# Three later RMS norms: rows turned without their scale at the end of the block that makes them, inverse roots spread over a row and multiplied in behind the turning

## The chip, the cores and the metric

One core of a Trainium2 chip runs the whole program. The metric is the device time of one execution in microseconds (us), taken as the median of several runs. The core's engines run side by side, each through its own list of instructions in order, and wait for each other through semaphores: PE (TensorE, matrix products and transposes into the accumulators `ps`), PEld (PE's loading of the stationary operand), DVE (VectorE), ACT (ScalarE), POOL (GpSimd) and SP, which starts transfers.

## What is computed

Two transformer-like layers on 256 tokens of width 1024, in float32. Four RMS norms with a gain over the width stand in it; the change touches the last three of them (norms 2, 3 and 4 below):

```
x  = x + gate1 * (mix @ w_out)                       # first layer, end of its mixer
h2 = rms_norm(x, norm2_gain) * (1 + scale2) + shift2 # norm 2
x  = x + gate2 * peer(h2, ...)                       # starts with h2 @ w_query
h  = rms_norm(x, norm1_gain_2)                       # norm 3
proj = h @ w_in_2
...
x  = x + mixed @ w_o_2
h2 = rms_norm(x, norm2_gain_2)                       # norm 4
gate, up = split(h2 @ w_ffn_in_2)
x  = x + (silu(gate) * up) @ w_ffn_out_2

def rms_norm(x, gain):   # per token
    return x * rsqrt(mean(x * x) + 1e-6) * gain
```

## The kernel before

Every large product runs as three passes of split operands: a float32 operand is written as a high part (a rounded copy, type fp32r) and a low part (operand minus high part), and PE adds high x high, high x low and low x high. Weights arrive in a ring by DMA and are cut into units of 128x512. For each unit ACT makes the high part (`split_hi`, L286, a CAST of 128x512), then DVE the low part (`split_lo`, L291, a TENSOR_TENSOR of 128x512), then PE runs the unit's products (L301). There are four buffers for split units, so ACT may cast unit n+4 only when PE has finished unit n.

The program is a row of blocks. Between two blocks stands a barrier: each engine drains, and none goes on before all have. Tokens are kept as rows, `x[:, tt, :]`, with 128 tokens on the partitions and tt = 0 or 1. A product needs the left operand with the width on the partitions, so PE must turn x (transpose it): 16 transposes of 128x128 into four accumulator banks. Bank space is named by k, the width's eighth: `bank(k)` is 128 x 256, all 256 tokens.

A norm lies across a barrier. At the end of the block that makes x (`rows_stage` for w_out and w_o, and the expert block for norm 3), DVE adds each half of x (the semaphore `s_xsum` tells of it), ACT squares and sums each half (L493) and takes the square root of both (L495). Behind the barrier class `Norm` goes on. `inverse`: DVE takes the reciprocal of the two roots per partition (L515) and scales the rows of half 0 (L517); `other_row`: ACT scales the rows of half 1 (L521); `turn`: PE turns all 16 tiles (L377). Then, for q = 0 to 3, `hi(q)` on ACT makes the high parts of k = 2q and 2q+1 from the banks, with the gain as a per-partition scale (L534), and `lo(q)` on DVE makes the low parts. Norms 3 and 4 have no shift, and `lo` is one instruction for each k (L543, bank x gain - high). Norm 2 has a shift, and `lo` is two for each k (L548 writes `full` = bank x scale + shift, L552 subtracts).

The order of work on ACT and DVE in this stretch is written out by hand:

```
def norm_his(act, norm, seg, early=1):
    split_hi(unit 0); norm.other_row(act)
    for q in range(4):
        norm.hi(act, q)
        if q + 1 < 4: split_hi(unit q + 1)
def norm_los(dve, norm, seg, early=1):
    norm.inverse(dve); split_lo(unit 0)
    for q in range(4):
        norm.lo(dve, q)
        if q + 1 < 4: split_lo(unit q + 1)
```

(The two are shortened here to what they do.) Units 4, 5, ... follow behind. PE's first group of products uses one unit for each k: unit k needs the low part of k (`await_k`) and the low part of the weights (`await_unit`). So unit 4 stands behind all four rounds on ACT and on DVE. The four first units' casts wait for no product of this block.

Of the kernel before, what the change touches and what calls it, by code (L numbers as in the profile page):

```python
# [16 lines left out]
F32 = mybir.dt.float32  # L17
F32R = mybir.dt.float32r
U32 = mybir.dt.uint32
ALU = mybir.AluOpType  # L20
ACT = mybir.ActivationFunctionType
# [123 lines left out]
def build(nc, A, out):  # L145
    with ExitStack() as ctx:
# [354 lines left out]
        class Norm:  # L501
# [53 lines left out]
            def await_k(self, pe, k):  # L555

                pe.wait_ge(self.s_lo, k + 1)

        class FirstNorm(Norm):

# [949 lines left out]
                        dve.scalar_tensor_tensor(out=v, in0=v, scalar=tiny[:, 16 + 4 * tt + hd:17 + 4 * tt + hd], in1=z,  # L1510
                                                 op0=ALU.mult, op1=ALU.mult)

        def rows_stage(tag, seg, chunks, upto, left, dve_part, turn=None, act_after=None, first=None, last=None, beside=None):

            s_steps, s_rows = sem(f"{tag}_steps"), sem(f"{tag}_rows_done")
            units = UPC * chunks
            n0, g0 = seg
            with nc.Block() as block:  # L1520
                @block.sync
                def _(sp):
                    st.issue(sp, upto)
                    if last:
                        last(sp)

                @block.tensor
                def _(pe):
                    def half(i, tt):

                        k, c = divmod(i, 2)
                        return three(pe, ps[:, 2 * tt + c, :], [a[:, k, tt * P:(tt + 1) * P] for a in left],
                                     [w[(g0 + i) % BUFFERS] for w in (w_hi, w_lo)], k == 0, k == units // 2 - 1)

                    if turn:
                        turn.turn(pe)
                    for i in range(units - 4):
                        if turn and i % 2 == 0:
                            turn.await_k(pe, i // 2)
                        await_unit(pe, g0 + i, 0)  # L1540
                        if i == 0 and first:
                            pe.wait_ge(s_steps, TT)
                        half(i, 0)
                        half(i, 1).then_inc(unit_used, 1)
                    for i in range(units - 4, units):
                        if turn and i % 2 == 0:
                            turn.await_k(pe, i // 2)
                        await_unit(pe, g0 + i, 0)
                        mm = half(i, 0)
                    mm.then_inc(s_rows, 1)  # L1550
                    for i in range(units - 4, units):
                        half(i, 1).then_inc(unit_used, 1)

                @block.scalar
                def _(act):
                    if turn:
                        norm_his(act, turn, seg)
                    for i in range(AHEAD if turn else 0, units):
                        split_hi(act, n0 + i // UPC, g0 + i, i % UPC, 0)
                    if act_after:  # L1560
                        act_after(act)

                @block.vector
                def _(dve):
                    step = Steps(dve, s_steps)
                    if first:
                        first(dve, step)
                    if turn:
                        norm_los(dve, turn, seg)
                    for i in range(AHEAD if turn else 0, units):  # L1570
                        split_lo(dve, n0 + i // UPC, g0 + i, i % UPC, 0)
                        if beside:
                            beside(dve, i)
                    for tt in range(TT):
                        if tt == 0:
                            dve.wait_ge(s_rows, 1)
                        else:
                            dve.wait_ge(unit_used, used_value(g0 + units - 1))
                        dve_part(dve, step, tt)
# [17 lines left out]


        s_cols = sem("mods_added")

        def mods_beside_rows(dve, i):
            if i in (5, 7, 9):
# [5 lines left out]
            elif i == 13:  # L1608
# [4 lines left out]
                                         op0=ALU.add, op1=ALU.mult)  # L1613

        rows_stage("w_out", n_wout, 4, n_query[0] + SLOTS, (x_hi, x_lo), add_mix, Turn("mix1", mix), sum_roots,
                   beside=mods_beside_rows)


        first_sems = retired()
# [26 lines left out]
            sem("query_" + n) for n in (  # L1646
                "params", "rows_act", "rows_dve", "squares", "std", "normed", "keys_transposed", "keysT", "transposed",
                "qT_dve", "qT_act", "scores", "scores_dve", "scores_act", "steps"))
        norm2 = Norm("norm2", h, x, norm_scale, norm_shift, at(O_P1, KT, S))
        with nc.Block() as block:  # L1650
            @block.gpsimd
            def _(pool):
# [134 lines left out]
        x_back = at(O_R + TT * D, TT, D)  # L1787
        got = [at(o, 1024) for o in (O_ONE, O_ST)]
        UG = P // 4
        expert_sems = retired()  # L1790
        a_hi, a_lo = ([atr(first, 1024)] + [atr(rest + q % 2 * 1024, 1024) for q in range(1, UG)]
                      for first, rest in ((O_ONE + 1024, O_X_HI), (O_PICKS, O_X_LO)))
        with nc.Block() as block:
# [18 lines left out]
            @block.tensor  # L1812
            def _(pe):
                def gates(b):

                    pe.wait_ge(s_o1, b + 1)
                    pe.wait_ge(s_o2, b + 1)
                    if b >= 4:
                        pe.wait_ge(s_ge, b - 3)
                    for j in range(GT):  # L1820
                        mm = pe.matmul(ps[:, 4 + b % 4, j * P:(j + 1) * P], one1[b % 2][:, j, :], one2[b % 2][:, j, :],  # L1821
                                       start=True, stop=True)
                    mm.then_inc(s_gm, 1)

                for c in range(DG):
                    if c >= 2:
                        pe.wait_ge(s_G, c - 1)
                    for k in range(KT):
                        u = KT * c + k
                        await_unit(pe, g0 + u, 0)  # L1830
                        parts = [w[(g0 + u) % BUFFERS] for w in (w_hi, w_lo)]
                        for m in range(4):
                            ms = slice(m * P, (m + 1) * P)
                            for i, (a, b) in enumerate(((0, 0), (0, 1), (1, 0))):
                                mm = pe.matmul(ps[:, c % 2 * 2 + m // 2, m % 2 * S:(m % 2 + 1) * S], parts[a][:, ms],  # L1835
                                               (x_hi, x_lo)[b][:, k, :], start=k == 0 and i == 0 and m % 2 == 0,
                                               stop=k == KT - 1 and i == 2, skip_group_check=True)
                        mm.then_inc(unit_used, 1)
                        if u == KT * GATE0 - 2:
                            pe.wait_ge(s_gn, 1)  # L1840
                            transposes(pe, [(psf[:, 2048 + (i * TT + tt) * P:2048 + (i * TT + tt + 1) * P],
                                             pickT[:, i, tt * P:(tt + 1) * P])
                                            for i in range(3) for tt in range(TT)]).then_inc(s_t, 1)
                        if u in slot_of:
                            gates(slot_of[u])

                def half(i, tt):

                    tile, c = divmod(i, 2)
                    q = tile // 4  # L1850
                    ts = slice(tile % 4 * S + tt * P, tile % 4 * S + (tt + 1) * P)
                    return three(pe, ps[:, 4 + 2 * tt + c, :], [v[q][:, ts] for v in (a_hi, a_lo)],
                                 [w[(g1 + i) % BUFFERS] for w in (w_hi, w_lo)], tile == 0, tile == P - 1)

                pe.wait_ge(s_ge, NB4)
                for i in range(2 * P - 4):
                    if i % 8 == 0:
                        pe.wait_ge(s_al, i // 8 + 1)
                    await_unit(pe, g1 + i, 0)
                    half(i, 0)  # L1860
                    half(i, 1).then_inc(unit_used, 1)
                    if i == 8 * 29:
                        pe.wait_ge(s_gate, 1)
                        transposes(pe, [(ps[0:KT, 0, 0:P], mod_cols[:, 5 * KT:6 * KT])]).then_inc(s_gt, 1)
                for i in range(2 * P - 4, 2 * P):
                    await_unit(pe, g1 + i, 0)
                    mm = half(i, 0)
                mm.then_inc(s_rows, 1)
                for i in range(2 * P - 4, 2 * P):
                    half(i, 1).then_inc(unit_used, 1)  # L1870

            @block.scalar
            def _(act):
# [211 lines left out]
        p2 = at(O_P2, TT, N_P2)  # L2085
        O_W = O_P2 + TT * N_P2

        norm3 = Norm("norm1_2", h, x, gain_cols[:, 2, :])


        HH = 8
# [687 lines left out]
                   first=mix_hg)  # L2779

        s_xsum, s_xsq = sem("x3_rows"), sem("x3_squares")

        def add_wo(dve, step, tt):

            dve.tensor_tensor(x[:, tt, :], x[:, tt, :], product_rows(tt), ALU.add).then_inc(s_xsum, 1)

        rows_stage("w_o", n_wo, 4, n_ffi[0] + SLOTS, (x_hi, x_lo), add_wo, Turn("mixed_rows", mixed), sum_roots)


        norm4 = Norm("norm2_2", h, x, gain_cols[:, 3, :])  # L2790

        ff = at(O_F, FT, S)
        ff_hi, ff_lo = (Pieces([atr(O_F + i * FT * S + t * S, min(t + 2, 4), S) for t in (0,) + tuple(range(2, FT, 4))])
# [154 lines left out]
```

## Time and profile before

| | |
|---|---|
| median of 3 runs | 1665.2 us (1664.97 to 1665.54) |
| the profiled execution | 1664.77 us, its span (first to last instruction) 1663.1 us |
| PE busy | 1583.0 us, 95% of the span |
| DVE, ACT busy | 1224.1 us (74%), 890.1 us (54%) |
| mean granted TensorE clock | 0.981 of full speed (1.00 is 2.4 GHz, 0.50 is 1.2 GHz) |

The time is that of the whole execution; 1.67 us of it lie outside the span. A row of the timeline gives start, duration, engine, line, operation, output and inputs with their shape, the number of equal instructions that were merged into it, and in brackets how long the engine had been idle and who ended that. Merged instructions overlap a little on DVE and ACT: two of 0.48 us can end 0.84 or 0.88 us after the first began.

### The profile page before, as it was taken

The numbers are of one execution on the slowest core, as the hardware profiler recorded it, in microseconds if no ns is written. First come the engines' busy times: TensorE is split into PE (matmuls) and PEld (weight loads), VectorE is DVE, ScalarE is ACT, GpSimd is POOL, SyncE is SP. The second block draws the span as 40 slices with busy tenths as digits, with TensorE's granted clock in tenths as the row PEclk, the third lists the DMA queues.
The fourth block names the chain that finished last, engine by engine and source line by source line (L and its number), as shares of the span: only waits on it lengthen the run. The fifth ranks groups of instructions, "written<-read, shape, count | busy, mean of one in ns | idle before, by whom it ended". The sixth has DMA issues, their size and how long they took to land. (4 is left out here: it accounts for less than half of the span.)

```text
span 1663.1 us, 26478 instructions
## 1 busy us (share of the span) xinstructions
PE 1583.0 (95%) x10351; PEld 1423.5 (86%) x10351; DVE 1224.1 (74%) x2475; ACT 890.1 (54%) x1506; POOL 41.8 (3%) x82
## 2 busy tenths in 40 slices
PE   5998888999999999999999999899999999989998
PEld 5977767999999999988888888797888787789997
DVE  5877765889997999966676787657886757654664
ACT  6775455554545555555555555556565646455453
POOL 0023000000000000000000000020000000000000
PEclk9999899999999999999999999999999999999999
DMA  9944353667766554567688776655443222445552
GB/s 329 369 160 130 105 168 114 215 220 239 227 205 213 154 164 144 174 227 242 240 291 286 246 248 236 223 165 164 134 147 129 98 76 102 154 150 178 187 193 102
DMA packets 111664, 313.85 MB, mean 189 GB/s; under 512 B 9440, under 2 KB 10040, under 8 KB 102072
## 3 DMA queue, kind: packets, MB, share of 16 engines
q1 hardware_dynamic: 100008, 276.95, 50.0%
q10 hardware_dynamic: 11040, 33.66, 6.0%
q8 instruction: 82, 1.34, 0.3%
q0 software_dynamic: 496, 1.59, 0.3%
q14 instruction: 38, 0.31, 0.1%
HBM read 293.28 MB, written 18.89 MB: 188 GB/s over the span
## 5 line engine op out<-in xcount | busy, mean ns | idle before, releaser
L301 PE MATMUL ps<-parts,parts 128*128 128x512 f32 (+1 forms) x4992 | 969.7, 356 | 13.7 <-DVE parts L291 11.7
L301 PEld LDWEIGHTS ps<-parts,parts 128*128 128x128 f32 x4992 | 823.0, 191 | 148.3 <-DVE parts L291 12.4
L286 ACT CAST parts<-lead 128x512 fp32r<-128x512 f32 x940 | 579.8, 620 | 622.3 <-PE ps L301 400.4
L291 DVE TENSOR_TENSOR parts<-lead,parts 128x512 fp32r<-128x512 f32 x940 | 641.0, 688 | 320.7 <-ACT parts L286 317.2
L1835 PE MATMUL ps<-parts,parts 128*128 128x256 f32 x3072 | 385.4, 285 | 4.5 <-DVE parts L291 4.5
L1835 PEld LDWEIGHTS ps<-parts,parts 128*128 128x128 f32 x3072 | 372.6, 192 | 5.5 <-DVE parts L291 5.5
L377 PE MATMUL ps<-lead,mem 128*128 128x128 f32 (+2 forms) x292 | 44.9, 316 | 39.3 <-ACT mem L521 23.3
L377 PEld LDWEIGHTS ps<-lead,mem 128*128 128x128 f32 (+2 forms) x292 | 39.6, 158 | 45.6 <-ACT mem L521 24.8
L2012 DVE TENSOR_SCALAR mem<-lead,mem 128x128 f32<-128x128 f32 x256 | 71.0, 339 | 0.0
L1821 PE MATMUL ps<-mem 128*128 128x128 f32 x512 | 67.8, 275 | 0.7 <-DVE mem L2012 0.7
L1821 PEld LDWEIGHTS ps<-mem 128*128 128x128 f32 x512 | 62.8, 192 | 1.1 <-issue 1.1
L2009 DVE TENSOR_SCALAR mem<-lead,mem 128x128 f32<-128x128 f32 x256 | 55.5, 279 | 0.0
L2019 DVE TENSOR_TENSOR mem<-mem 128x1024 f32<-128x1024 f32 x32 | 39.0, 1220 | 6.8 <-DMA mem<-act_spill 6.8
L2024 DVE TENSOR_TENSOR parts<-mem,parts 128x1024 fp32r<-128x1024 f32 x32 | 39.0, 1218 | 0.5 <-ACT parts L1895 0.5
L1899 ACT COPY mem<-ps 128x512 f32<-128x512 f32 x64 | 37.0, 579 | 0.0
L1895 ACT CAST parts<-mem 128x1024 fp32r<-128x1024 f32 x32 | 33.5, 1046 | 5.4 <-DVE mem L2019 5.4
L1878 ACT ACTIVATE mem<-ps 128x1024 f32<-128x1024 f32 x32 | 32.6, 1020 | 0.8 <-PE ps L1835 0.8
L2200 PEld LDWEIGHTS ps<-mem 128*128 128x128 f32 x256 | 29.8, 192 | 0.6
L2200 PE MATMUL ps<-mem 128*128 128x128 f32 x256 | 29.9, 275 | 0.0
L480 POOL DMA_DIRECT2D gate_rows<-mem x1 | 0.6, 577 | 883.5 <-DVE mem L2068 883.5
L1350 PEld LDWEIGHTS ps<-mem 64*64 64x64 f32 x512 | 15.8, 135 | 6.8 <-POOL mem L1335 4.0
L1350 PE MATMUL ps<-mem 64*64 64x64 f32 x512 | 17.1, 220 | 4.7 <-POOL mem L1335 2.5
(342 smaller groups left out, 983.5 us busy)
## 6 DMA issues: line engine op xcount, KB each, us to landing
lead<-in_peer_expert_down SPq DMA_DIRECT2D x64, 1024.0 KB, 5.5
lead<-in_peer_expert_up SPq DMA_DIRECT2D x64, 1024.0 KB, 6.0
lead<-in_w_in SPq DMA_DIRECT2D x50, 1024.0 KB, 5.1
lead<-in_w_ffn_in SPq DMA_DIRECT2D x22, 1024.0 KB, 5.1
act_spill<-mem ACTq DMA_DIRECT2D x32, 512.0 KB, 5.1
mem<-act_spill ACTq DMA_DIRECT2D x32, 512.0 KB, 3.5
mem<-in_w_ada SPq DMA_DIRECT2D x29, 512.0 KB, 7.0
lead<-in_w_ffn_out SPq DMA_DIRECT2D x11, 1024.0 KB, 4.9
```

The lines of the kernel that those rows point to most:

```text
L286: act.copy(w_hi[g % BUFFERS], st.words(n, u * UNIT, UNIT)).then_inc(hi_ready, 1)
L291: dve.tensor_tensor(w_lo[g % BUFFERS], st.words(n, u * UNIT, UNIT), w_hi[g % BUFFERS].bitcast(F32), ALU.subtract).then_inc(lo_ready, 1)
L301: mm = pe.matmul(o, lhs[a], rhs[b], start=start and i == 0, stop=stop and i == 2, skip_group_check=True, **kw)
L377: last = pe.transpose(o, i, ident[0:i.shape[0], 0:i.shape[0]])
L1821: mm = pe.matmul(ps[:, 4 + b % 4, j * P:(j + 1) * P], one1[b % 2][:, j, :], one2[b % 2][:, j, :], start=True, stop=True)
L1835: mm = pe.matmul(ps[:, c % 2 * 2 + m // 2, m % 2 * S:(m % 2 + 1) * S], parts[a][:, ms], (x_hi, x_lo)[b][:, k, :], start=k == 0 and i == 0 ...
L1899: act.copy(G[:, :, b * GT:(b + 1) * GT], ps[:, 4 + b % 4, :].rearrange("p (t i) -> p i t", i=P)).then_inc(s_ge, 1)
L2009: one = dve.tensor_scalar(one1[b % 2][:, j, :], iota, pick(0, b * GT + j), None, ALU.is_equal)
L2012: one = dve.tensor_scalar(one2[b % 2][:, j, :], iota, pick(1, b * GT + j), pick(2, b * GT + j), ALU.is_equal, ALU.mult)
L2019: dve.tensor_tensor(got[q % 2], got[q % 2], at(O_R + q * 1024, 1024), ALU.mult).then_inc(s_pr, 1)
L2024: dve.tensor_tensor(a_lo[q], got[q % 2], a_hi[q].bitcast(F32), ALU.subtract).then_inc(s_al, 1)
L2200: mm = pe.matmul(psf[:, 2048 + u * P:2048 + (u + 1) * P], k, q, start=True, stop=True)
```

## The change

A class `LateNorm` takes the place of `Norm` for norms 2, 3 and 4. PE turns x itself, without the inverse root, already in the block that makes x (`turn_early`, the last thing on PE's list there). Behind the barrier DVE multiplies the identity by the inverse roots (two tiles of 128x128, `diag`), PE multiplies it by a matrix of ones (one matmul of 128x256, so that every partition holds the inverse root of every token), and ACT copies that to `diag` in SBUF. Then DVE makes `full` = bank x gain x inverse root for each k, ACT the high part from `full` (plus the shift in norm 2), and DVE the low part from `full` and the high part. `norm_his` and `norm_los` are unchanged.

```diff
+        class LateNorm(Norm):
+            def turn_early(self, pe, s_src, first=1):
+                for tt in range(TT):
+                    pe.wait_ge(s_src, max(tt + 1, first))
+                    last = transposes(pe, [(psf[:, self.bank0 * 512 + (k * TT + tt) * P:self.bank0 * 512 + (k * TT + tt + 1) * P],
+                                            self.src[:, tt, k * P:(k + 1) * P]) for k in range(KT)])
+                last.then_inc(self.s_t, 1)
+            def inverse(self, dve):
+                dve.reciprocal(tiny[:, 4:6], tiny[:, 2:4]).then_inc(self.s_inv, 1)
+                dve.wait_ge(self.s_inv, 1)
+                for tt in range(TT):
+                    one = dve.tensor_scalar(self.diag[:, tt * P:(tt + 1) * P], ident, tiny[:, 4 + tt:5 + tt], None, ALU.mult)
+                one.then_inc(self.s_diag, 1)
+            def other_row(self, act):
+                act.wait_ge(self.s_spread, 1)
+                act.copy(self.diag, self.by_token).then_inc(self.s_row, 1)
+            def turn(self, pe):
+                pe.wait_ge(self.s_diag, 1)
+                pe.matmul(self.by_token, ones, self.diag, start=True, stop=True).then_inc(self.s_spread, 1)
+            def hi(self, act, q):
+                for k in (2 * q, 2 * q + 1):
+                    act.wait_ge(self.s_full, k + 1)
+                    act.activation(x_hi[:, k, :], self.full[:, k, :], ACT.Identity,
+                                   bias=0.0 if self.shift is None else self.shift[:, k:k + 1]).then_inc(self.s_hi, 1)
+            def lo(self, dve, q):
+                if q == 0:
+                    dve.wait_ge(self.s_t, 1)
+                    dve.wait_ge(self.s_row, 1)
+                for k in (2 * q, 2 * q + 1):
+                    dve.scalar_tensor_tensor(out=self.full[:, k, :], in0=self.bank(k), scalar=self.scale[:, k:k + 1],
+                                             in1=self.diag, op0=ALU.mult, op1=ALU.mult).then_inc(self.s_full, 1)
+                for k in (2 * q, 2 * q + 1):
+                    dve.wait_ge(self.s_hi, k + 1)
+                    if self.shift is None:
+                        dve.tensor_tensor(x_lo[:, k, :], self.full[:, k, :], x_hi[:, k, :].bitcast(F32), ALU.subtract)\
+                            .then_inc(self.s_lo, 1)
...
@@ rows_stage, at the end of PE's list
                     for i in range(units - 4, units):
                         half(i, 1).then_inc(unit_used, 1)
+                    if pe_after:
+                        pe_after(pe)
...
+                   pe_after=lambda pe: norm2.turn_early(pe, s_xsum), beside=mods_beside_rows)
...
+                norm3.turn_early(pe, s_xsum, TT)
...
+                   pe_after=lambda pe: norm4.turn_early(pe, s_xsum))
```

Norm 3 waits with `first=TT` for both halves of x before its first transpose, since the expert block's product lies in the banks that the turned rows go to.

On PE the 16 transposes (L377) move across the barrier (the two branches). At norm 3, before:

```order
L301 MATMUL ps<-parts_51,parts_49 128x512
L301 MATMUL ps<-parts_52,parts_49 128x512
L301 MATMUL ps<-parts_51,parts_50 128x512
L1793 UNCONDITIONAL_BRANCH
L2161 UNCONDITIONAL_BRANCH
L377 MATMUL ps<-lead,mem 128x128 x16
L301 MATMUL ps<-parts_49,parts_51 128x256
```

And of the change, at the same place (L595 is the matmul with the ones):

```order
L301 MATMUL ps<-parts_51,parts_49 128x512
L301 MATMUL ps<-parts_52,parts_49 128x512
L301 MATMUL ps<-parts_51,parts_50 128x512
L377 MATMUL ps<-lead,mem 128x128 x16
L1860 UNCONDITIONAL_BRANCH
L2229 UNCONDITIONAL_BRANCH
L595 MATMUL ps<-mem,lead 128x256
L301 MATMUL ps<-parts_49,parts_51 128x256
```

The transposes now stand ahead of the barrier, and one matmul stands behind it. On DVE, behind the barrier at norm 4, before (L291 is the low part of a weight unit, L543 the low parts of x):

```order
L515 RECIPROCAL lead<-lead 128x2
L517 TENSOR_SCALAR mem<-mem,lead 128x1024
L291 TENSOR_TENSOR parts_52<-lead,parts_51 128x512
L543 SCALAR_TENSOR_TENSOR parts_50<-ps,lead,parts_49 128x256 x2
L291 TENSOR_TENSOR parts_52<-lead,parts_51 128x512
L543 SCALAR_TENSOR_TENSOR parts_50<-ps,lead,parts_49 128x256 x2
L291 TENSOR_TENSOR parts_52<-lead,parts_51 128x512
```

And of the change (L610 makes `full`, L615 the low parts of x; there are four such rounds):

```order
L583 RECIPROCAL lead<-lead 128x2
L586 TENSOR_SCALAR mem<-lead 128x128 x2
L291 TENSOR_TENSOR parts_52<-lead,parts_51 128x512
L610 SCALAR_TENSOR_TENSOR mem<-ps,lead,mem 128x256 x2
L615 TENSOR_TENSOR parts_50<-mem,parts_49 128x256 x2
L291 TENSOR_TENSOR parts_52<-lead,parts_51 128x512
L610 SCALAR_TENSOR_TENSOR mem<-ps,lead,mem 128x256 x2
L615 TENSOR_TENSOR parts_50<-mem,parts_49 128x256 x2
L291 TENSOR_TENSOR parts_52<-lead,parts_51 128x512
```

A round has four instructions for x instead of two here, and the second pair waits for ACT, which itself waits for the first pair.

## Rows read from the trace of the kernel before

**Rows 1.** The page: busy time of PE, and the group of transposes.

```profile
PE 1583.0 (95%) x10351; PEld 1423.5 (86%) x10351; DVE 1224.1 (74%) x2475; ACT 890.1 (54%) x1506; POOL 41.8 (3%) x82
...
L377 PE MATMUL ps<-lead,mem 128*128 128x128 f32 (+2 forms) x292 | 44.9, 316 | 39.3 <-ACT mem L521 23.3
```

**Rows 2.** Timeline at norm 4.

```profile
1465.39 0.29 ACT L495 ACTIVATE lead<-lead 128x2 f32<-128x2 f32 x1
1465.98 0.17 DVE L515 RECIPROCAL lead<-lead 128x2 f32<-128x2 f32 x1 [1.80 <-PEq L1520]
...
1466.53 1.14 ACT L521 ACTIVATE mem<-mem,lead 128x1024 f32<-128x1024 f32 x1
...
1467.73 3.68 PE L377 MATMUL ps<-lead,mem 128*128 128x128 f32 x16 [4.82 <-ACT mem L521]
1468.88 0.84 ACT L534 ACTIVATE parts<-ps,lead 128x256 fp32r<-128x256 f32 x2 [1.21 <-PE ps L377]
1469.61 0.62 ACT L286 CAST parts<-lead 128x512 fp32r<-128x512 f32 x1
1469.76 0.88 DVE L543 SCALAR_TENSOR_TENSOR parts<-ps,lead,parts 128x256 fp32r<-128x256 f32 x2 [2.23 <-ACT parts L534]
...
1471.06 9.16 PE L301 MATMUL ps<-parts,parts 128*128 128x256 f32 x67
...
1477.98 0.62 ACT L286 CAST parts<-lead 128x512 fp32r<-128x512 f32 x1 [0.82 <-PE ps L301]
```

**Rows 3.** Timeline at norm 2.

```profile
217.87 1.06 ACT L493 ACTIVATE mem<-mem 128x1024 f32<-128x1024 f32 x1 [1.57 <-DVE mem L1591]
...
219.64 0.17 DVE L515 RECIPROCAL lead<-lead 128x2 f32<-128x2 f32 x1 [1.80 <-PEq L1520]
...
222.55 1.02 ACT L534 ACTIVATE parts<-ps,lead 128x256 fp32r<-128x256 f32 x2 [1.21 <-PE ps L377]
...
223.60 1.00 DVE L548 TENSOR_SCALAR mem<-ps,lead 128x256 f32<-128x256 f32 x2 [2.40 <-ACT parts L534]
...
224.98 6.99 PE L301 MATMUL ps<-parts,parts 128*128 128x512 f32 x24
225.18 0.68 DVE L291 TENSOR_TENSOR parts<-lead,parts 128x512 fp32r<-128x512 f32 x1
...
225.78 0.99 DVE L548 TENSOR_SCALAR mem<-ps,lead 128x256 f32<-128x256 f32 x2
...
232.54 3.69 PE L301 MATMUL ps<-parts,parts 128*128 128x512 f32 x15 [0.57 <-DVE parts L291]
```

**Rows 4.** Timeline at norm 3.

```profile
1075.88 1.06 ACT L493 ACTIVATE mem<-mem 128x1024 f32<-128x1024 f32 x1 [1.47 <-DVE mem L2077]
...
1077.65 0.17 DVE L515 RECIPROCAL lead<-lead 128x2 f32<-128x2 f32 x1 [1.80 <-PEq L1793]
...
1082.74 11.47 PE L301 MATMUL ps<-parts,parts 128*128 128x256 f32 x89
...
1089.32 0.62 ACT L286 CAST parts<-lead 128x512 fp32r<-128x512 f32 x1 [0.82 <-PE ps L301]
```

**Rows 5.** Stretches: length, PE busy (count), granted clock, DMA share, GB/s.

```profile
1073.40:1077.10 3.70, 0.00 (x0) 1.00 0.08 30
...
1079.40:1082.70 3.30, 3.29 (x16) 0.50 0.03 3
...
1471.00:1473.00 2.00, 2.00 (x11) 0.50 0.00 0
```

**Rows 6.** Groups of instructions, shapes apart.

```profile
L2009 DVE TENSOR_SCALAR mem<-lead,mem 128x128 f32<-128x128 f32 x256 | 55.5, 279 | 0.0
...
L2263 PE MATMUL ps<-mem,lead 128*128 128x256 f32 x32 | 9.6, 382 | 0.0
...
L1428 ACT COPY mem<-ps 128x256 f32<-128x256 f32 x10 | 3.7, 372 | 9.2 <-PE ps L1350 8.9
```

**Rows 7.** Timeline of PE: transposes of the query block, clock at 1.00.

```profile
275.74 1.09 PE L377 MATMUL ps<-lead,mem 128*128 128x128 f32 x8 [1.99 <-DVE mem L1709]
```

More of the change, by code:

```diff
@@ L557, in await_k, with __init__, signals @@
                 pe.wait_ge(self.s_lo, k + 1)
+        class LateNorm(Norm):
+            def __init__(self, tag, src, scale, shift, full, bank0, spread):
+                self.bank0, self.src, self.scale, self.shift, self.full = bank0, src, scale, shift, full
+                self.diag, self.by_token = spread, ps[:, (bank0 + 4) % 8, 0:S]
+                self.s_t = lasting_sem(f"{tag}_transposed")
+            def signals(self, tag):
+                (self.s_inv, self.s_diag, self.s_spread, self.s_row, self.s_full, self.s_hi, self.s_lo) = (
+                    sem(f"{tag}_{n}") for n in ("inverse", "diagonal", "spread", "spread_out", "full", "hi", "lo"))
+            def turn_early(self, pe, s_src, first=1):
[33 more added lines that the diff above has]
+                            .then_inc(self.s_lo, 1)
+                    else:
+                        dve.scalar_tensor_tensor(out=x_lo[:, k, :], in0=self.full[:, k, :], scalar=self.shift[:, k:k + 1],
+                                                 in1=x_hi[:, k, :].bitcast(F32), op0=ALU.add,
+                                                 op1=ALU.subtract).then_inc(self.s_lo, 1)
@@ L1511, in _, with rows_stage @@
                                                  op0=ALU.mult, op1=ALU.mult)
-        def rows_stage(tag, seg, chunks, upto, left, dve_part, turn=None, act_after=None, first=None, last=None, beside=None):
+        def rows_stage(tag, seg, chunks, upto, left, dve_part, turn=None, act_after=None, first=None, last=None, beside=None, pe_after=None):
             s_steps, s_rows = sem(f"{tag}_steps"), sem(f"{tag}_rows_done")
@@ L1599, in build @@
         s_cols = sem("mods_added")
+        norm2 = LateNorm("norm2", x, norm_scale, norm_shift, at(O_P1, KT, S), 4, at(O_C + 2 * D, S))
         def mods_beside_rows(dve, i):
@@ L1615, in build @@
         rows_stage("w_out", n_wout, 4, n_query[0] + SLOTS, (x_hi, x_lo), add_mix, Turn("mix1", mix), sum_roots,
-                   beside=mods_beside_rows)
+                   pe_after=lambda pe: norm2.turn_early(pe, s_xsum), beside=mods_beside_rows)
         first_sems = retired()
@@ L1648, in build @@
                 "qT_dve", "qT_act", "scores", "scores_dve", "scores_act", "steps"))
-        norm2 = Norm("norm2", h, x, norm_scale, norm_shift, at(O_P1, KT, S))
+        norm2.signals("norm2")
         with nc.Block() as block:
@@ L1789, in build @@
         UG = P // 4
+        norm3 = LateNorm("norm1_2", x, gain_cols[:, 2, :], None, h.rearrange("p a d -> p (a d)").rearrange("p (k t) -> p k t", t=S), 4, at(O_S, S))
         expert_sems = retired()
@@ L2086, in build @@
         O_W = O_P2 + TT * N_P2
-        norm3 = Norm("norm1_2", h, x, gain_cols[:, 2, :])
+        norm3.signals("norm1_2")
         HH = 8
@@ L2781, in build @@
         s_xsum, s_xsq = sem("x3_rows"), sem("x3_squares")
+        norm4 = LateNorm("norm2_2", x, gain_cols[:, 3, :], None,
+                         h.rearrange("p a d -> p (a d)").rearrange("p (k t) -> p k t", t=S), 4, at(O_S, S))
         def add_wo(dve, step, tt):
             dve.tensor_tensor(x[:, tt, :], x[:, tt, :], product_rows(tt), ALU.add).then_inc(s_xsum, 1)
-        rows_stage("w_o", n_wo, 4, n_ffi[0] + SLOTS, (x_hi, x_lo), add_wo, Turn("mixed_rows", mixed), sum_roots)
-        norm4 = Norm("norm2_2", h, x, gain_cols[:, 3, :])
+        rows_stage("w_o", n_wo, 4, n_ffi[0] + SLOTS, (x_hi, x_lo), add_wo, Turn("mixed_rows", mixed), sum_roots,
+                   pe_after=lambda pe: norm4.turn_early(pe, s_xsum))
+        norm4.signals("norm2_2")
         ff = at(O_F, FT, S)
```

## Prediction

> **What bounds the kernel now.** I read the page first: PE is busy for 95% of the span [rows 1], so nearly all work of DVE and ACT lies beside PE's, and a change to a norm counts only where PE waits for it. The group of transposes shows such a place: its 39.3 us of idle time ahead include 23.3 us ended by L521, the scaling of the second half of the rows, in four norms [rows 1]. Then I read the timeline at each of the three norms. At norm 4 the root begins at 1465.39 and lasts 0.29, the reciprocal starts behind the barrier at 1465.98, L521 runs from 1466.53 to 1467.67, the transposes begin at 1467.73 and take 3.68, and the first product begins at 1471.06 [rows 2]. So from the reciprocal (called R from here on) to the first product pass 5.1 us, and at norms 2 and 3 as much: 224.98 - 219.64 = 5.3 and 1082.74 - 1077.65 = 5.1 [rows 3, 4]. In that time PE only turns rows.
>
> What the reader should look for next is when PE first runs on without being fed by the norm. The ring has four buffers, so the cast of unit 7 tells when unit 3 is finished and unit 4 can begin: 1477.95 at norm 4 and 1089.29 at norm 3 (the casts at 1477.98 and 1089.32, both ended by PE, less a hop of 0.03) [rows 2, 4]. There PE itself set the pace. At norm 2 PE began unit 4 at 232.54, after waiting 0.57 for DVE's low part [rows 3]. **My measure of the change is when unit 4 begins**: from unit 4 on PE runs at its own pace, so a shift there is a shift of the end.
>
> **Removed and moved.** Gone from the path are the scaling of rows (L517, and L521's 1.14 us) and, behind the barrier, the 16 transposes. These took 3.68 us at norm 4 [rows 2], at a granted clock of 0.50 as at norm 3 [rows 5]. Ahead of the barrier the clock was still 1.00, 3.7 us after the last product [rows 5], and at 1.00 eight transposes took 1.09, of which one alone is about 0.28, so 0.116 each [rows 7]: 16 take about 2.0.
>
> Where does PE do them? At norm 2 the second half of x is ready at 217.84, ACT's square starts on it at 217.87 [rows 3], and eight transposes end by 219.0; the root ends at R - 0.30 = 219.34, as it does at norm 4 (1465.68 against 1465.98) [rows 2]. So they hide behind ACT's square and root; without that cover they would cost their 1.1 us. Norm 4 has the same order. At norm 3 all 16 wait for the second half, at 1075.85 [rows 4], and end at 1077.9 at the earliest, 0.55 after the root at 1077.35. The barrier waits for PE too, so R comes late by 0.55 there. In the run shown the clock fell between 1077.10 and 1079.40 [rows 5], ahead of which only ten transposes fit; the other six at 0.23 (3.68 / 16) would make R late by about 1.1, and all 16 at the low clock by 2.2. I take 0.8.
>
> **Added ahead of the first `full`.** From R: reciprocal and hop 0.21; the two diagonal tiles, 0.28 each with some overlap [rows 6], 0.50; hop to PE 0.06 (L521's end to the first transpose [rows 2]); a matmul of 128x256 in float32, 0.38 [rows 6]; hop 0.04 (ACT's pair ends at 1469.72, L543 starts at 1469.76 [rows 2]); ACT's copy, 0.37 [rows 6]; hop 0.04. Sum 1.60. If the clock is 0.50 by then the matmul costs some 0.3 more (transposes 0.23 against 0.116 say up to twice as long), so 1.60 to 1.90; I take R + 1.75. ACT's cast and DVE's low part of unit 0 fit beside it.
>
> **The rounds behind it.** This is where the change costs. Before, ACT and DVE both read the bank, and DVE's round at norm 4 was two instructions (0.88 together) and a weight unit, less than PE needs for two units. Now one round is a chain of DVE, ACT, DVE. From the start of the first `full`: the second starts 0.40 later and ends at 0.88 (the new instruction has the form of L543: bank, scalar, SBUF operand) [rows 2]; hop 0.04; ACT's second high part starts at 0.92; the cast of the next unit follows 0.37 later, at 1.29 (in the rows a pair takes 0.84, each about 0.48, and the cast starts 0.73 after the pair's start [rows 2]); it lasts 0.62, to 1.91; hop 0.04; DVE's low part of the unit starts at 1.95, and the next `full` follows 0.60 later (225.18 to 225.78) [rows 3]. **One round takes 2.55 us.** The low parts of x fit between: the first is ready about 1.45 after the first `full`, so the first product starts near R + 3.2, at 1469.2 at norm 4, 1.9 us earlier than before.
>
> Unit 4 needs three whole rounds and a fourth up to the low part of its weights: 7.65 + 1.95 + 0.68 + 0.06 = 10.35. So it begins at R + 1.75 + 10.35 = R + 12.1. In norm 2 the high parts add the shift; a pair with scale and shift took 1.02 against 0.84 [rows 2, 3], so I add 0.1 a round: R + 12.5.
>
> - Norm 2: 219.64 + 12.5 = 232.14 against 232.54: -0.4.
> - Norm 3: 1077.65 + 0.8 + 12.1 = 1090.55 against 1089.29: +1.25.
> - Norm 4: 1465.98 + 12.1 = 1478.08 against 1477.95: +0.1.
>
> The sum is about **+0.9 us**. The head start of the first product is used up by unit 4: PE begins early, then waits for units 2, 3 and 4. Behind unit 4 DVE needs 0.60 a unit and PE about 1.4, so the supply is ahead again.
>
> **Which time it starts from.** The profiled execution took 1664.77 (span 1663.1 and 1.67 around it), so it would become 1665.7. The median of the runs, 1665.2, lies 0.4 above the profiled one; the time I predict is 1666.1 as a median. A measurement of this kernel can tell about 0.2% from no change, 3.3 us.
>
> **Bounds of the unknown costs.** The spread: 0.15 either way at each norm, 0.45 in all. The round: it decides four times at each of three norms, so 0.1 us more or less is 1.2 us in the total. Below, 2.18, the round of norm 2 before, which also had four instructions for x and a unit [rows 3]; above, 2.87, if nothing overlaps (next part). R at norm 3: late by 0.55 to 2.2.
>
> **The rivals.**
>
> *Faster: the rounds keep the old pace.* If the chain closes at 2.18 or less, unit 4 stops deciding, and the earlier first product counts. It would start at R + 3.2: 222.9, 1081.7 and 1469.2 against 224.98, 1082.74 and 1471.06, so 2.1 + 1.0 + 1.9 = 5.0 us less: 1660.2. For it speaks norm 2's round of 2.18 with four instructions; against it, that there ACT's high parts did not wait for DVE. It is decided at a round near 2.2.
>
> *Faster in part: the clock stays at 1.00.* With transposes in the gap, PE never rests as long as the 3.7 us of the row at norm 3 [rows 5]. Before, the clock was 0.50 in the stretch from 1471.00 to 1473.00, with products running [rows 5], and rose after it; at norm 3 the transposes alone filled 3.3 us at 0.50. If it stays up, up to half of such a stretch, about 1 us a norm, is won on PE, 3 us in all: 1663.1. Against it: PE is not what unit 4 waits for, so the gain vanishes into the same wait. The Trainium skill, "TensorE: Matmul & The Clock Gate", section "Why this matters for your kernels", advises against idle gaps between bursts of matmuls, and by it this gain would come; the same page, section "Part 4: PE-mode transpose", says that the full clock does not come in on transposes, by which it would not. The trace agrees with the second as far as it goes: 3.3 us full of transposes ran at 0.50 to their end [rows 5].
>
> *Slower: the chain has no overlap.* If each step waits for the whole of the one before, a round is 0.48 + 0.48 + 0.04 + 0.48 + 0.62 + 0.04 + 0.68 and a last hop of 0.05, so 2.87. That is 0.32 x 12 = 3.8 us more than forecast: 1669.9. It passes 0.2% from a round of about 2.75. For it: the pairs now wait on semaphores one by one. Against it: where the rows show pairs, they overlap.
>
> *The same, but later: norm 3 turns at the low clock.* All 16 transposes at 0.23 hold the barrier until 1079.6: 1.4 us more than forecast, 1667.5.
>
> **How the numbers follow.** The forecast has 53%, within 1664.0 to 1668.3 by the bounds of spread, norm 3 and a tenth of a round. Norm 3 at the low clock has 12%, the clock staying up 8%, the rounds at the old pace 13%, no overlap 14%. Faster by over 0.2%: 13% and a little of the clock's case, 0.14. Slower: 0.15. Same: 0.71. The range leaves out the two outer cases except their near edges: 1662.3 to 1668.8.
>
> **What would show it right or wrong.** After the change: transposes at L377 ahead of each reciprocal, in about 2 us; at norm 3 a reciprocal that waits for PE's drain, 0.5 to 1.1 later after the second half of x than before; the first product about 3.2 after R; PE waiting for DVE's L291 two or three times in the next 9 us, unseen before at norms 3 and 4; unit 4 at R + 12. The forecast falls if PE does not wait there (round too long in my sum), if the distance between two first `full`s of neighbouring rounds is not near 2.55, or if a stage behind takes up a shift.

## The result, and the profile after

| | before | changed |
|---|---|---|
| median of 20 runs each | 1664.6 us | 1668.4 us |
| span of the profiled execution | 1663.1 us | 1665.6 us |
| ratio, 95% interval | | 1.0024 [1.0015, 1.0034] |

The change makes the kernel slower by some 4 us. Single executions of either kernel lie up to 6 us from their median, so I don't read its place from the two spans but from a **stretch** that each norm has in every kernel: from the start of ACT's square of the second half of x (L493) to the start of the cast of unit 8, which PE releases by finishing unit 4. It begins when x is there and ends when PE has left the norm's first units behind.

| stretch, us | norm 2 | norm 3 | norm 4 |
|---|---|---|---|
| before | 16.39 | 14.93 | 15.26 |
| changed | 16.44 | 18.34 | 15.60 |
| difference | +0.05 | +3.41 | +0.34 |

The sum is +3.8 us, the distance of the medians. Such a close fit is partly luck, since these are the stretches of one execution of each kernel, and in other profiles the same code at a norm differs by up to half a microsecond (next section). Outside the stretches, where the code is the same, this pair of executions also differs: the first kernel's clock was 0.66 in 1411 to 1416 and in 1438 to 1443, the changed one's 0.61 in 1159 to 1163. In all, the changed one lost 1.7 us more before norm 3's stretch and 3.0 less between norms 3 and 4. So its span shows +2.5 only.

The page, PE's busy time and the group of transposes, against [rows 1]:

```profile
PE 1585.3 (95%) x10357; PEld 1423.6 (85%) x10357; DVE 1230.7 (74%) x2494; ACT 886.8 (53%) x1506; POOL 41.0 (2%) x82
...
L377 PE MATMUL ps<-lead,mem 128*128 128x128 f32 (+2 forms) x292 | 41.3, 297 | 26.7 <-ACT mem L521 6.1
```

17 of the 23 us of idle time that L521 ended are gone, as meant (the rest belongs to the first norm). They did not come back as time. Timeline of the changed kernel at norm 4, against [rows 2]:

```profile
1466.41 1.06 ACT L493 ACTIVATE mem<-mem 128x1024 f32<-128x1024 f32 x1 [1.58 <-DVE mem L2855]
1466.43 1.09 PE L377 MATMUL ps<-lead,mem 128*128 128x128 f32 x8 [0.44 <-DVE mem L2855]
...
1468.18 0.17 DVE L583 RECIPROCAL lead<-lead 128x2 f32<-128x2 f32 x1 [1.80 <-PEq L1583]
...
1468.38 0.48 DVE L586 TENSOR_SCALAR mem<-lead 128x128 f32<-128x128 f32 x2
...
1468.92 0.70 PE L595 MATMUL ps<-mem,lead 128*128 128x256 f32 x2 [1.40 <-DVE mem L586]
1469.66 0.37 ACT L591 COPY mem<-ps 128x256 f32<-128x256 f32 x1 [0.83 <-PE ps L595]
1470.14 0.88 DVE L610 SCALAR_TENSOR_TENSOR mem<-ps,lead,mem 128x256 f32<-128x256 f32 x2 [0.58 <-ACT mem L591]
...
1472.61 0.87 DVE L610 SCALAR_TENSOR_TENSOR mem<-ps,lead,mem 128x256 f32<-128x256 f32 x2
...
1480.26 2.98 PE L301 MATMUL ps<-parts,parts 128*128 128x256 f32 x23 [0.17 <-DVE parts L291]
...
1482.01 0.62 ACT L286 CAST parts<-lead 128x512 fp32r<-128x512 f32 x1 [1.06 <-PE ps L301]
```

Here the chain is the one that was laid out: transposes beside ACT's square, the matmul with the ones (called the spread from here on), and rounds 2.47 apart. Unit 4 begins 12.08 after R, the start of the reciprocal. Norm 3, against [rows 4]:

```profile
1077.66 1.06 ACT L493 ACTIVATE mem<-mem 128x1024 f32<-128x1024 f32 x1 [1.47 <-DVE mem L2145]
1077.68 3.48 PE L377 MATMUL ps<-lead,mem 128*128 128x128 f32 x16 [2.58 <-DVE mem L2145]
...
1078.84 0.29 ACT L495 ACTIVATE lead<-lead 128x2 f32<-128x2 f32 x1
1081.48 0.17 DVE L583 RECIPROCAL lead<-lead 128x2 f32<-128x2 f32 x1 [3.86 <-PEq L1860]
...
1081.68 1.17 DVE L586 TENSOR_SCALAR mem<-lead 128x128 f32<-128x128 f32 x2
1081.92 0.84 POOL L1035 MEMSET mem<- 128x896 f32 x1 [32.17 <-POOLq L1860]
...
1082.90 0.70 PE L595 MATMUL ps<-mem,lead 128*128 128x256 f32 x2 [1.74 <-DVE mem L586]
...
1084.12 0.88 DVE L610 SCALAR_TENSOR_TENSOR mem<-ps,lead,mem 128x256 f32<-128x256 f32 x2 [1.27 <-ACT mem L591]
...
1096.00 0.62 ACT L286 CAST parts<-lead 128x512 fp32r<-128x512 f32 x1 [1.06 <-PE ps L301]
```

Two things are new. The transposes take 3.48, and the reciprocal starts 3.82 after the square, against 1.77 at every norm before: the root has long been done, and the barrier waits for PE. And DVE's two diagonal tiles take 1.17, beside a memset of GpSimd. Norm 2, against [rows 3]:

```profile
220.37 0.17 DVE L583 RECIPROCAL lead<-lead 128x2 f32<-128x2 f32 x1 [1.80 <-PEq L1583]
...
221.10 1.17 PE L595 MATMUL ps<-mem,lead 128*128 128x256 f32 x2 [1.39 <-DVE mem L586]
...
230.76 1.63 PE L301 MATMUL ps<-parts,parts 128*128 128x512 f32 x6 [0.30 <-DVE parts L291]
...
233.33 1.85 PE L301 MATMUL ps<-parts,parts 128*128 128x512 f32 x7 [0.94 <-DVE parts L291]
```

The changed kernel in stretches: length, PE busy (count), PEld, DVE, ACT, POOL, granted clock, DMA share, GB/s, against [rows 5]:

```profile
221.00:222.30 1.30, 1.17 (x2) 0.45 (x2) 0.74 (x2) 0.01 (x1) 0.00 (x0) 0.57 0.97 403
...
1078.00:1081.20 3.20, 3.16 (x16) 2.76 (x13) 0.00 (x0) 1.10 (x3) 0.00 (x0) 0.50 0.00 0
...
1082.90:1083.60 0.70, 0.70 (x2) 0.30 (x2) 0.00 (x0) 0.00 (x0) 0.62 (x2) 1.00 0.10 6
...
1085.60:1091.00 5.40, 5.40 (x25) 5.40 (x26) 4.97 (x12) 2.99 (x7) 4.48 (x15) 0.50 0.00 0
...
1471.60:1476.00 4.40, 4.40 (x20) 4.40 (x21) 4.09 (x9) 2.10 (x6) 0.00 (x0) 0.50 0.00 0
```

At norm 3 nearly all transposes ran at 1.2 GHz. For the spread the clock was back at 1.00 there, and the first products behind it ran at 1.2 GHz again, as they did at norm 4, although PE had turned rows in the gap.

### The profile page after: what moved, and what is told of

The parts are those of the page before. It is cut to its first block and busy times, and to the rows that moved or that the text cites. A ratio compares the mean times of both kernels' runs of the same rounds, so it can differ in the third digit from the quotient of the medians.

```text
span 1665.6 us, 26514 instructions
## 1 busy us (share of the span) xinstructions
PE 1585.3 (95%) x10357; PEld 1423.6 (85%) x10357; DVE 1230.7 (74%) x2494; ACT 886.8 (53%) x1506; POOL 41.0 (2%) x82
## 5 line engine op out<-in xcount | busy, mean ns | idle before, releaser
L291 DVE TENSOR_TENSOR parts<-lead,parts 128x512 fp32r<-128x512 f32 x940 | 640.2, 688 | 319.7 <-ACT parts L286 315.3
L377 PE MATMUL ps<-lead,mem 128*128 128x128 f32 (+2 forms) x292 | 41.3, 297 | 26.7 <-ACT mem L521 6.1
L377 PEld LDWEIGHTS ps<-lead,mem 128*128 128x128 f32 (+2 forms) x292 | 36.2, 147 | 33.0 <-issue 9.7
```

The lines of the kernel that those rows point to most:

```text
L291: dve.tensor_tensor(w_lo[g % BUFFERS], st.words(n, u * UNIT, UNIT), w_hi[g % BUFFERS].bitcast(F32), ALU.subtract).then_inc(lo_ready, 1)
L377: last = pe.transpose(o, i, ident[0:i.shape[0], 0:i.shape[0]])
```

## The experiments

In all of them the rest of the kernel stands as it was. Stretches are in us, for norms 2, 3 and 4, and come from one profiled execution of each kernel; ratios are to the kernel before, over many runs.

**Which norm costs.** `only3`: `LateNorm` at norm 3 alone. `only24`: at norms 2 and 4 alone.

```diff
-        norm2 = LateNorm("norm2", x, norm_scale, norm_shift, at(O_P1, KT, S), 4, at(O_C + 2 * D, S))
+        norm2 = Norm("norm2", h, x, norm_scale, norm_shift, at(O_P1, KT, S))
```

(`only3` has this and the same for norm 4, `only24` for norm 3.)

> Only norm 3 is changed; norms 2 and 4 stand as before. I measure each norm by its stretch: from the start of ACT's second square (L493) to the start of the cast of unit 8, which unit 4's end releases. Before: 16.39, 14.93, 15.26 us at norms 2, 3, 4; with the whole change 16.44, 18.34, 15.60. Theory (norm 3 pays, since its transposes hold the barrier): stretch at norm 3 about 18.3, the other two as before, ratio about 1.0020. Rival (the cost is spread evenly over the three norms, by the chain of rounds): a third of the loss, ratio about 1.0008, and the stretch at norm 3 near 16.2.

> Only norms 2 and 4 are changed; norm 3 stands as before. Theory: stretches 16.4, 14.9, 15.6 us, ratio 1.0002, not to be told from 1. Rival (cost spread evenly): 2.5 us, ratio about 1.0015.

`only3`: 1.0020 [1.0004, 1.0035], stretches 16.38, 18.11, 14.79. `only24`: 1.0001 [0.9990, 1.0012], stretches 15.95, 14.63, 15.61. Norm 3 carries the loss; norms 2 and 4 together change nothing that can be measured. The same code also shows here how far a stretch differs between two profiles: 16.44 and 15.95 for the changed norm 2, 14.93 and 14.63 for the old norm 3, 15.26 and 14.79 for the old norm 4. At norm 2 the difference is the spread, 1.17 in the changed kernel and 0.70 in `only24`, at another clock. A difference of less than half a microsecond between two stretches therefore needs its parts from the timeline.

**Norm 3's two charges.** `poolwait` lets GpSimd start the memset seen above only when ACT has copied the spread row:

```diff
+                pool.wait_ge(norm3.s_row, 1)
                 level_masks(pool, lev, 7, s_lv, True)
                 pool.memset(sT, 0.0).then_inc(s_zero, 1)
```

`behind3` turns norm 3's rows behind the barrier: four tiles (k = 0, 1), then the spread, then the other twelve; DVE waits for each pair of k. They still carry no scale.

```diff
+            def turn(self, pe):
+                self.tiles(pe, 0)
+                super().turn(pe)
+                for q in range(1, 4):
+                    self.tiles(pe, q)
...
-                norm3.turn_early(pe, s_xsum, TT)
```

`both3` has both.

> The whole change, but GpSimd's memsets at the start of norm 3's block wait until the spread row is out. In the changed kernel DVE's two diagonal tiles took 1.17 us at norm 3 against 0.48 at norms 2 and 4, with a memset of GpSimd beside them. Theory (the two share a way to SBUF and the tile waits for the memset): 0.48 us, and the stretch at norm 3 falls by 0.7 to about 17.6. Rival (the tiles are slow for another reason, as the barrier's lateness): still 1.17, stretch 18.3.

> The whole change, but at norm 3 PE turns the rows behind the barrier: the four tiles of the first round, then the matmul with ones, then the other twelve tiles, which DVE awaits round by round. Theory (holding the barrier costs 2.05 us of norm 3's 3.4): the reciprocal comes back to about 1.8 us behind the second square's start, and the stretch at norm 3 falls from 18.34 to about 16.0; ratio to before about 1.0010. Rival (the slow rounds and the two tiles of the diagonal are what costs at norm 3): the stretch stays above 17.5.

> Norm 3 alone is altered against the changed kernel, in two ways together: its transposes stand behind the barrier, and GpSimd's memset waits until the spread row has been copied. Theory: the two charges at norm 3 are separate and add. The late reciprocal took 1.5 us of the stretch (18.34 to 16.83 in the kernel with the transposes behind), the slow diagonal tiles 0.6 (18.34 to 17.72 in the kernel with the waiting memset): so about 16.2, and the time falls by some 2.1 us from the changed kernel's, to a ratio of 1.001. What is left above 15.6 (norm 4 of the changed kernel) is the spread at the half clock. Rival: the low clock under the first products is the bound by then, and the second remedy brings nothing: the stretch stays at 16.8.

`poolwait`, one run of 1669.6 us (1664.1 before), has a norm 3 of 17.72; its timeline there:

```profile
1078.79 3.01 PE L377 MATMUL ps<-lead,mem 128*128 128x128 f32 x16 [2.58 <-DVE mem L2145]
...
1082.12 0.17 DVE L583 RECIPROCAL lead<-lead 128x2 f32<-128x2 f32 x1 [3.38 <-PEq L1860]
1082.32 0.48 DVE L586 TENSOR_SCALAR mem<-lead 128x128 f32<-128x128 f32 x2
...
1082.86 1.22 PE L595 MATMUL ps<-mem,lead 128*128 128x256 f32 x2 [1.06 <-DVE mem L586]
...
1084.55 0.84 POOL L1035 MEMSET mem<- 128x896 f32 x1 [33.62 <-ACT mem L591]
```

The tiles take 0.48 as soon as the memset is out of their way. That the stretch falls by 0.6, as expected, is partly luck: besides the 0.69 of the tiles, R came 0.47 earlier in this execution (3.35 after the square, the transposes taking 3.01), and the spread ran at the low clock and took 0.52 more (1.22). In `behind3` the reciprocal starts 1.76 after the square again and the stretch is 16.83. That is 0.8 above what I expected: the tiles took 1.17 as before, and the spread, 0.70 at norm 3 of the changed kernel, took 1.22 at the low clock. Ratio 1.0012 [0.9997, 1.0028]. `both3` comes to 16.15 and 1.0012 [0.9999, 1.0026]; its timeline at norm 3:

```profile
1079.89 1.06 ACT L493 ACTIVATE mem<-mem 128x1024 f32<-128x1024 f32 x1 [1.47 <-DVE mem L2163]
...
1081.66 0.17 DVE L583 RECIPROCAL lead<-lead 128x2 f32<-128x2 f32 x1 [1.80 <-PEq L1879]
...
1081.86 0.48 DVE L586 TENSOR_SCALAR mem<-lead 128x128 f32<-128x128 f32 x2
...
1082.54 1.08 PE L595 MATMUL ps<-mem,lead 128*128 128x256 f32 x2
...
1096.04 0.62 ACT L286 CAST parts<-lead 128x512 fp32r<-128x512 f32 x1 [1.07 <-PE ps L301]
```

So the two charges are separate and add. `both3` differs from `behind3` by 0.7, the tiles. The late R is worth 2.06, of which 1.5 shows in the stretch of `behind3`, since its spread is 0.52 slower. With both gone norm 3 stands 0.5 above norm 4's 15.6, most of it the spread's 1.08 against 0.70. The times can't tell these kernels from each other; the stretches can, together with their timelines.

**The rounds, and the clock behind them.** `ahead` writes the `full` tiles one round ahead, so that ACT's high parts find theirs ready:

```diff
             def lo(self, dve, q):
+                if q == 0:
+                    self.fulls(dve, 0)
+                if q < 3:
+                    self.fulls(dve, q + 1)
```

> The whole change, but DVE makes the scaled rows (full) one round ahead, so that it need not wait for ACT inside a round. Theory that the chain DVE, ACT, DVE sets unit 4: the distance between rounds falls from 2.48 to about 2.1 us, the first product comes some 0.6 us later, and the stretches at norms 2 and 4 shrink by about 1 us (15.4 and 14.6). Rival (PE at the low clock sets unit 4, and the rounds are only just as long): rounds as short, but the stretches stay within 0.3 us or grow by up to 0.6, as the first product does.

1.0017 [1.0002, 1.0031]; stretches 15.33, 18.66, 15.86. Rounds shrink (at norm 4 one is 2.05). Norm 2 goes as the theory had it: it gains 0.6 against the 15.95 of `only24`, whose spread took 0.70 as here (1.1 against the changed kernel, 0.5 of which is the spread's clock). Norm 4 goes as the rival had it and loses 0.3. Norm 3 loses 0.3 too, with R 0.5 earlier (3.29 after the square) and the spread 0.5 slower (1.22). One stretch of `ahead` behind norm 4's first product:

```profile
1478.00:1483.00 5.00, 5.00 (x27) 5.00 (x26) 5.00 (x13) 3.25 (x7) 0.00 (x0) 0.53 0.00 0
```

PE is busy throughout at 0.53 (and so is DVE): once the rounds stop deciding, the products at the low clock do. To see the two apart, three kernels fill PE's gaps with matmuls of the ones by constants, some 0.45 us each (two rows of 0.22), into a bank that nobody reads, so that the clock has no gap to fall in: `warm_after` the changed kernel, `warm_ahead` the one with rows ahead, `warm_before` the first kernel.

```diff
+        def warm(pe, n, bank):
+            for _ in range(n):
+                pe.matmul(ps[:, bank, 0:S], ones, at(O_CONST, S), start=True, stop=True, skip_group_check=True)
...
             def turn(self, pe):
+                warm(pe, 2, 1)
                 pe.wait_ge(self.s_diag, 1)
                 pe.matmul(self.by_token, ones, self.diag, start=True, stop=True).then_inc(self.s_spread, 1)
+                warm(pe, 4, 1)
```

(and 1 to 5 of them ahead of transposes in the block before; `warm_ahead` has 5 in place of the 4 behind the spread; `warm_before` has 6 or 9 ahead of the barrier and 4 behind it.)

> The whole change, with such filling matmuls between the transposes, before the matmul with ones and behind it. Theory (chain of rounds decides at norms 2 and 4, holding the barrier at norm 3): the clock stays at 1.00, the stretches at norms 2 and 4 change by less than 0.4 (from 15.95 and 15.6), and at norm 3 the 16 transposes take 2.0 in place of 3.5, so that its stretch falls by about 1.5 to 16.8. Rival (the low clock decides at norms 2 and 4): stretches there fall by 1 us or more.

> The whole change, with scaled rows made one round ahead on DVE and with the filling matmuls: both bounds are loosened at once. Theory (either bound alone takes the other's place): stretches of 14.5 or less at norm 2, 14.0 at norm 4 and 15.5 at norm 3, so 2 to 3 us less than the two edits alone, ratio to before about 0.999. Rival (a third bound, such as ACT, stands right behind): stretches as in the run with rows ahead (15.3, 15.9).

> The kernel before, with idle PE time at norms 2, 3 and 4 filled by matmuls whose result nobody reads (6 or 9 of 128x256 ahead of the barrier, 4 behind it), so that the clock should not fall. Theory (the low clock under transposes and first products costs): transposes take 2.0 us in place of 3.7, the products start at full speed, the stretches shrink by 1.5 to 2 us at norms 3 and 4 and little at norm 2, where DVE sets the pace; in all 3 to 4 us, ratio about 0.998. Rival (the supply of parts by ACT and DVE decides in the kernel before too): stretches the same within 0.4, ratio 1.

| | ratio, 95% interval | norm 2 | norm 3 | norm 4 |
|---|---|---|---|---|
| `warm_after` | 1.0034 [1.0020, 1.0048] | 16.08 | 16.83 | 15.70 |
| `warm_ahead` | 0.9992 [0.9977, 1.0007] | 14.47 | 15.50 | 14.21 |
| `warm_before` | 0.9987 [0.9973, 1.0000] | 15.93 | 13.19 | 13.19 |

In all three the clock stayed at 1.00 in these places. PE's timeline of `warm_after` at norm 3 (L562 is the filling):

```profile
1078.91 1.97 PE L377 MATMUL ps<-lead,mem 128*128 128x128 f32 x16 [0.42 <-DVE mem L2156]
...
1085.29 3.14 PE L301 MATMUL ps<-parts,parts 128*128 128x256 f32 x24 [0.24 <-DVE parts L624]
1089.02 1.67 PE L301 MATMUL ps<-parts,parts 128*128 128x256 f32 x12 [0.59 <-DVE parts L291]
1091.49 1.66 PE L301 MATMUL ps<-parts,parts 128*128 128x256 f32 x12 [0.81 <-DVE parts L291]
1093.96 6.23 PE L301 MATMUL ps<-parts,parts 128*128 128x256 f32 x50 [0.81 <-DVE parts L291]
```

With the clock up PE waits for DVE ahead of units 2, 3 and 4, and unit 4 comes no sooner: at norm 4 15.70 against 15.60. At norm 3 the stretch falls by 1.5, and R alone comes 1.5 earlier (2.31 after the square against 3.82). With rows ahead and the clock up together norm 4 falls to 14.21. So rounds and low clock are two bounds close behind each other, and taking away one shows the other. The first kernel has rounds that keep up, and there the clock alone brings norms 3 and 4 to 13.19. Its time shows less than its stretches: they fall by 4.3 in sum, and the ratio is 0.9987 with an interval that touches 1.

**The best parts together.** `best`: rows ahead with filling at norm 2; `Norm` with filling at norms 3 and 4. Three of its lines, against the kernel before:

```diff
+        norm2 = LateNorm("norm2", x, norm_scale, norm_shift, at(O_P1, KT, S), 4, at(O_C + 2 * D, S))
...
+        norm3.early = 4
...
+        norm4.early = 4
```

> The new normalization with its rows one round ahead at norm 2 alone, the old one at norms 3 and 4, and matmuls that nobody reads in TensorE's gaps at all three. Theory: the stretches of the three norms add, and each brings what it brought elsewhere: norm 2 about 14.5 us as in the kernel that had both at norm 2, norms 3 and 4 about 13.2 as in the kernel before with filled gaps; against 16.4, 14.9 and 15.3 before that is -1.9 - 1.7 - 2.1 = -5.7 us, ratio about 0.997, clock 1.00 in all three. Rival: the clock that the matmuls keep up here falls in other places, or norm 2's shortening is taken up by its next wait; then the stretches are shorter but the ratio is 0.999 or above.

0.9974 [0.9960, 0.9987]: 1660.4 us against 1664.8. Stretches 14.49, 13.18, 13.18. Its clock in stretches at norms 2, 3 and 4:

```profile
219.00:226.00 7.00, 5.54 (x27) 4.29 (x27) 4.48 (x12) 4.58 (x11) 0.00 (x0) 1.00 0.52 183
...
1081.70:1090.00 8.30, 8.29 (x69) 8.30 (x70) 7.16 (x15) 6.07 (x13) 7.25 (x17) 1.00 0.39 128
...
1464.00:1472.00 8.00, 8.00 (x69) 8.00 (x69) 6.77 (x15) 5.78 (x13) 0.00 (x0) 1.00 0.39 126
```

It beats the first kernel, and by the two ratios the changed one too, by about what the stretches say (-5.7; the time says -4.4, interval -6.7 to -2.2). That its norm 2 is better than that of `warm_before` is shown by the stretch (14.49 against 15.93), not by the times, whose intervals overlap.

## Why the prediction was right in kind and short in size

The forecast was +0.9 us and the result +3.8: 1668.4, near the upper edge of the range of 1662.3 to 1668.8 and just above the 1664.0 to 1668.3 of the forecast itself. The direction and the mechanism held: the first product comes earlier at norms 2 and 4, and the four rounds take the head start back. What was short is the terms, nearly all at norm 3.

- **Norm 3's R, "I take 0.8" late.** It was 2.05 late (3.82 - 1.77): +1.25. The clock fell within the first third of a microsecond of the transposes, where I let ten of the 16 run at full speed because the clock before had fallen between 1077.10 and 1079.40 [rows 5]. That was the rival "norm 3 turns at the low clock", to which I gave 12%. In other executions of the same transposes the clock fell later, and R stood 3.59 (`only3`), 3.35 (`poolwait`) and 3.29 (`ahead`) behind the square, so 1.5 to 2.05 late. `behind3` shows that the barrier's wait is the cause: with the transposes behind it R is back at 1.76, and the stretch is 1.5 shorter. At the full clock, in `warm_after`, R is late by 0.54, the 0.55 of the prediction's lower bound.
- **The diagonal tiles, 0.50.** Right at norms 2 and 4 (0.48), but 1.17 at norm 3: +0.7. I had not asked what GpSimd does there. `poolwait` shows it.
- **The spread matmul, 0.38, and R + 1.75.** It takes 0.70 at the full clock and 1.17 at the low one. In float32 it stands as two instructions in the trace ("x2"), and so do the rows from which I took 382 ns [rows 6]: that was the price of one half. The first `full` came at R + 1.96 (norm 4), R + 2.42 (norm 2) and R + 2.64 (norm 3).
- **The round, 2.55 (2.65 at norm 2).** It was 2.47 (2.58). Three rounds give back 0.2 at each norm. At norm 4 this cancels the spread, so it is luck that unit 4 at R + 12.08 was forecast at 12.1. At norm 2 it was R + 12.96 against 12.5, nearly all of it the low clock under the spread; in `only24`, where the spread ran at 1.00, norm 2's stretch is 15.95, the -0.4 of the forecast.
- **Unit 4 itself.** I took its length as unchanged. A unit that begins after a wait takes 1.67 (the rows of twelve products above) and its buffer was free 1.75 after its start; before, at norm 4, the casts of units 7 and 8 stand 1.5 apart. That is another 0.2 at norms 3 and 4.

Together, against the forecast: norm 2 +0.45, norm 3 +2.15, norm 4 +0.25, so 0.95 + 2.85 = 3.8.

The rivals. *Rounds at the old pace*: refuted at 2.47, and even the 2.05 of `ahead` did not bring the gain, since PE's clock then decided. *The clock stays at 1.00*: it did not, 0.50 under the products of norms 3 and 4; and `warm_after` shows that the gain would have vanished into the same wait, as the forecast held against it. *No overlap*: refuted at 2.47. The transposes did not keep the clock up: at norm 3 it fell as they began, and 16 in a row ran at 0.50 to their end (0.50 over 3.2 us). The filling with ordinary matmuls kept it at 1.00 each time. The Trainium skill, "TensorE: Matmul & The Clock Gate", section "Part 4: PE-mode transpose", says that the full clock does not come in on transposes. The trace of the kernel before fits that, as the forecast said, but the later traces do not bear it out. In the changed kernel PE ran no matmul between the 16 transposes of norm 3 and the spread, and the spread ran at 1.00. In `behind3` the clock came back while PE was turning the last rows behind the spread (0.50 in 1089.4 to 1089.8, 0.62 in 1089.8 to 1090.2, with the first product at 1090.35). In `poolwait` it stayed at 0.50 behind the same transposes.

Of what would show it wrong, one sign misled. In the changed kernel PE waits for L291 twice at norm 2 (0.30 and 0.94), once at norm 4 (0.17) and never at norm 3, though the rounds are nearly as long as forecast: at the low clock its products fill the rounds. Where the clock rose earlier the waits lie open, as in `warm_after`, and at norm 3 of `only3` ahead of units 3 and 4:

```profile
1094.03 1.67 PE L301 MATMUL ps<-parts,parts 128*128 128x256 f32 x12 [0.29 <-DVE parts L291]
...
1096.50 5.74 PE L301 MATMUL ps<-parts,parts 128*128 128x256 f32 x46 [0.81 <-DVE parts L291]
```

What stays open: whether a spread in one pass would help was not tried; nor is it shown why the clock falls and rises at other moments in other executions, at the norms and far from them.

## What to carry to other kernels

Work that is moved in front of a barrier to hide in idle time is hidden only where it ends before the other engines arrive; price it at the clock that an idle PE will have, not at the one it had before. Turning a stage of parallel readers into a chain (DVE, ACT, DVE) paid here only a round ahead, with the next bound, the clock, lifted too, and only at norm 2, where DVE had four instructions a round before as well (14.47 against 15.93 with filling alone). At norms 3 and 4 the old norm with filling stayed better even so (13.19 against 15.50 and 14.21). Measure such small changes by a stretch with fixed ends in the trace, since whole times here lie up to 6 us from their median, and look at its parts, since the stretch has a scatter of its own.

## What the hardware showed that I had not expected

- Two DVE tiles of 128x128 took 1.17 us beside a GpSimd memset of 0.84, and 0.48 without it. The first took 0.29, the second 0.97, and it ended 0.09 after the memset (1082.85 against 1082.76). At the same place the kernel before shows the reverse: DVE's scaling began first and took the 0.75 that it takes at norms 2 and 4, and the memset took 1.29.

```profile
1077.86 0.75 DVE L517 TENSOR_SCALAR mem<-mem,lead 128x1024 f32<-128x1024 f32 x1
...
1078.10 1.29 POOL L972 MEMSET mem<- 128x896 f32 x1 [30.05 <-POOLq L1793]
```

  The Trainium skill, "SBUF — State Buffer", section "SBUF: two separate sides", says that a DVE instruction in a 2-port mode and a GpSimd instruction take one shared pair of ports as an exclusive lock, and that the first to start holds it for its whole instruction. The trace agrees with the full wait in either order; no run here shows the mode of the DVE instructions, and by its record, which is rough on GpSimd, the memset began 0.04 after the second tile.
- Useless matmuls, 13 of them at norm 3 and 10 at norm 4, made the first kernel's stretches there shorter by 1.7 and 2.1 us (`warm_before`): with them the 16 transposes at norm 4 took 1.92, not 3.68.
- The same place can run at either clock in two executions: the spread at norm 2 took 1.17 in the changed kernel and 0.70 in `only24`, whose norm 2 is the same code.
